# Extra rows of the big experts: spread by TensorE from SBUF instead of summed in memory

**Trace summary.** The page is one execution under the profiler, slowest core; times in us unless marked ns, Lnnn a source line. Parts: engine busy times, 40 slices in busy tenths (PEclk is TensorE's granted clock), DMA queues, the critical chain, the costliest instruction groups (busy, mean ns, idle before and its releaser), DMA issues.

```text
span 1462.8 us, 21694 instructions
## 1 busy us (share of the span) xinstructions
PE 1437.8 (98%) x8470; PEld 734.1 (50%) x8470; DVE 605.0 (41%) x1041; ACT 329.6 (23%) x478; POOL 90.2 (6%) x194
## 2 busy tenths in 40 slices
PE   9999999999999999999999999999999999999997
PEld 8878788888883433333333333333333333333333
DVE  4443665447256423343333334323343233334327
ACT  6164777336130101011010101101111010101113
POOL 0011110000000000000000000000000000000000
PEclk9999999999999999999999999999999999999999
DMA  9011153323539999999999999999999999999995
GB/s 352 4 59 58 58 202 115 134 101 116 227 134 356 363 409 398 411 397 408 405 407 405 400 408 404 408 410 401 410 408 411 407 408 410 398 409 407 408 414 224
DMA packets 96411, 463.15 MB, mean 317 GB/s; under 512 B 8369, under 2 KB 8402, under 8 KB 63602
## 3 DMA queue, kind: packets, MB, share of 16 engines
q1 hardware_dynamic: 91442, 451.92, 77.9%
q0 software_dynamic: 3328, 9.44, 2.3%
q10 hardware_dynamic: 1600, 1.21, 0.3%
HBM read 456.26 MB, written 7.34 MB: 317 GB/s over the span
## 4 chain that ended last, share of the span: by engine, by line
PE 85%; DMA 12%; DVE 1%; ACT 1%; issue 0%; SPq 0%; DVEq 0%; POOLq 0%; ACTq 0%
PE psum L1186 26%; PE psum L694 18%; PE psum L1262 12%; DMA ring<-in_w_gu 11%; PE psum L1194 8%; PE psum L1154 4%; PE psum L1271 3%; PE psum L1245 2%; PE psum L920 2%; PE psum L878 2%; PE psum L734 2%; PE psum L1145 1%; PE psum L1031 1%; PE psum L866 1%; PE psum L891 1%; PE psum L1165 0%
## 5 line engine op out<-in xcount | busy, mean ns | idle before, releaser
L1186 PE MATMUL psum<-ring,MIX 128*64 128x512 f32 x2048 | 459.8, 598 | 6.3 <-DMA ring<-in_w_gu 5.9
L1186 PEld LDWEIGHTS psum<-ring,MIX 128*64 128x64 f32 x2048 | 140.9, 137 | 294.1 <-issue 289.8
L2410 DVE TENSOR_TENSOR X<-X,psum 128x1024 f32<-128x1024 f32 x60 | 73.3, 1222 | 262.5 <-PE psum L1154 245.2
L694 PE MATMUL psum<-ring_split,H_hi 128*128 128x512 f32 (+1 forms) x448 | 131.1, 377 | 0.3 <-DVE VGb L1873 0.3
L1262 PE MATMUL psum<-ring,RGb 128*64 128x512 f32 x512 | 120.0, 601 | 0.0
L1194 PE MATMUL psum<-ring,MIX 128*32 128x512 f32 x1024 | 119.4, 597 | 0.0
L1262 PE MATMUL psum<-ring,A 128*64 128x512 f32 x512 | 117.6, 599 | 0.3 <-DVE X L2410 0.3
L1708 ACT ACTIVATE y_hi<-psum,KDb 64x512 fp32r<-64x512 f32 x62 | 42.3, 682 | 296.4 <-PE psum L1262 296.0
L2397 DVE TENSOR_SCALAR H<-psum,KDb 16x256 f32<-16x256 f32 x64 | 30.5, 477 | 161.9 <-PE psum L1262 161.2
L694 PEld LDWEIGHTS psum<-ring_split,H_hi 128*128 128x128 f32 x448 | 81.4, 189 | 15.2 <-DVE VGb L1873 0.6
L1694 ACT ACTIVATE VGb<-psum 128x1024 f32<-128x1024 f32 x16 | 16.4, 1026 | 298.0 <-PE psum L1186 298.0
(11 more groups left out here) (356 smaller groups left out, 1707.7 us busy)
## 6 DMA issues: line engine op xcount, KB each, us to landing
ring<-in_w_gu SPq DMA_DIRECT2D x128, 2048.0 KB, 22.2
ring<-in_w_down SPq DMA_DIRECT2D x128, 1024.0 KB, 21.1
ring<-in_w_in SPq DMA_DIRECT2D x4, 2048.0 KB, 8.6
ring<-in_w_out SPq DMA_DIRECT2D x2, 2048.0 KB, 7.6
ring<-in_w_mk SPq DMA_DIRECT2D x2, 2048.0 KB, 7.9
ring<-in_w_mv SPq DMA_DIRECT2D x2, 2048.0 KB, 8.1
ring<-in_w_mq SPq DMA_DIRECT2D x2, 2048.0 KB, 7.6
ring<-in_w_mo SPq DMA_DIRECT2D x2, 2048.0 KB, 8.2
```

Source lines behind the costliest of these rows:

```text
L694: ins = mm(dst, lhsT=lhs(a, k), rhs=rhs(b, k), start=n == 0 and j == 0, stop=n == KT - 1 and j == 2)
L1186: last = mm(psum[h:h + CS, SET[b][u], :], lhsT=xs[b][:, k, 0:CS], rhs=gu_w(c)[:, k2, a:a + 512], start=k == 0, stop=k == KT - 1)
L2410: v.tensor_tensor(X[:, i, :], X[:, i, :], psum[:, 6:8, :].rearrange("p a b -> p (a b)"), ALU.add)\
```

**Old kernel.**

- median of 3 runs: 1462.07 us (1462.05 to 1462.85)
- profiled execution: 1464.48 us, span 1462.8 us
- TensorE busy: 1437.8 us (98%)
- VectorE / ScalarE / GpSimd busy: 605.0 / 329.6 / 90.2 us
- DMA: 463.15 MB, 398 to 414 GB/s in most slices of the expert stage
- chain that ended last: PE 85%, DMA 12% (ring<-in_w_gu 11%)
- granted TensorE clock: 0.997

**Task.**

```python
def expert_block(args):
    xb, e = args
    gu = xb @ w_gu[e] + b_gu[e]              # 1024 -> 2048
    gate, lin = gu[:, :D_EXPERT], gu[:, D_EXPERT:]
    gate = jnp.minimum(gate, SWIGLU_LIMIT)
    lin = jnp.clip(lin, -SWIGLU_LIMIT, SWIGLU_LIMIT)
    act = (lin + 1.0) * (gate * jax.nn.sigmoid(SWIGLU_ALPHA * gate))
    return act @ w_down[e] + b_down[e]       # 1024 -> 1024

ys = lax.map(expert_block, (xs, block_expert)).reshape(M, D) * slot_w[:, None]
out = jax.ops.segment_sum(ys, slot_tok, num_segments=N + 1)[:N]
...
return rmsnorm(x, g_final)
```

**Modification.** The extra rows of a big item stay in SBUF. The 16 columns of the extra rows are doubled in the array's 32-column quarters, so that PSUM holds two copies of each extra row; VectorE turns the first into the rounded rows and the second into what the rounding left, in `y_ex` (128 rows: four quarters of 32). `spread_extra` brings them to the tokens by products of 64 rows each, two for a tile of tokens. The sum in memory goes away, with its zeroing, its scatters, its load and its four additions. Tiles 0 and 1 are spread in one run after chunk 2, tile 1 in banks of its own, and tile 3 after the down products. The products of the first item's extra rows are done in the last run. The gains of the last norm are loaded behind the last weights.

```diff
-            sp.wait_ge(s_zero, 1)
-            for i in range(TT):
-                sp.dma_start(acc_dram[i * P:(i + 1) * P, :], no_sums).then_inc(s_accinit, 16)
...
-            sp.dma_start(g_fin, g_final.rearrange("(a d) -> a d", a=1).broadcast_to([P, D])).then_inc(s_gfin, 16)
...
-                if c == 2:
-                    sp.wait_ge(s_scat, 16 * pairs + 16)
-                    for i in range(TT):
-                        sp.dma_start(sums_at_end[i], acc_dram[i * P:(i + 1) * P, :]).then_inc(s_x[i], 16)
                 sp.wait_ge(s_gused, 8 * pairs + 4 + c + 1)
                 sp.dma_start(last_down_w(c), down_rows(d, c)).then_inc(s_m[4 + c], 16)
+            sp.dma_start(g_fin, g_final.rearrange("(a d) -> a d", a=1).broadcast_to([P, D])).then_inc(s_gfin, 16)
...
+            SPREAD = ((6, 7), (3, 4), (6, 7), (6, 7))
...
-            def spread_tile(i, stop=True):
+            def spread_tile(i):
                 for half in range(2):
-                    last = spread_half(i, half, R[half], stop)
+                    spread_half(i, half, SPREAD[i][half])
+
+            def spread_extra(i, slots, y):
+                for half in range(2):
+                    at = slice(half * CS, half * CS + CS)
+                    last = mm(psum[:, SPREAD[i][half], :], lhsT=slots[at, i * P:(i + 1) * P], rhs=y[at, :],
+                              start=False, stop=True, skip_group_check=True)
                 return last
 
             def spread_bias(i):
                 for half in range(2):
-                    last = mm(psum[:, R[half], :], lhsT=bias_gates[:, i * P:(i + 1) * P],
-                              rhs=bias_rhs[:, half * 512:half * 512 + 512], start=False, stop=True)
+                    last = mm(psum[:, SPREAD[i][half], :], lhsT=bias_gates[:, i * P:(i + 1) * P],
+                              rhs=bias_rhs[:, half * 512:half * 512 + 512], start=False, stop=True,
+                              skip_group_check=True)
                 return last
 
-            def spread(i, bias):
-                last = spread_tile(i, stop=not bias)
-                if bias:
-                    last = spread_bias(i)
-                last.then_inc(s_rsc, 1)
+            def spread(tiles, bias):
+                for i in tiles:
+                    spread_tile(i)
+                for i in tiles:
+                    last = spread_extra(i, slot_ex, y_ex)
+                    if bias:
+                        spread_extra(i, slot_ex_first, y_ex_first)
+                        last = spread_bias(i)
+                    last.then_inc(s_rsc, 1)
...
-                        if c == 1:
+                        if c == 2:
                             pe.wait_ge(s_oh, t - 1)
                             pe.wait_ge(s_ylo, t - 1)
                             if bias:
                                 pe.wait_ge(s_bd, 16)
-                        if c >= 1:
-                            pe.wait_ge(s_radd, 2 * t - 6 + c)
+                            pe.wait_ge(s_ltt, t)
+                            pe.wait_ge(s_radd, 2 * t - 5)
+                        if c == 3:
+                            pe.wait_ge(s_radd, 2 * t - 3)
...
-                    if spreads and c >= 1:
-                        spread(c - 1, bias)
+                    if spreads and c == 2:
+                        spread((0, 1), bias)
+                    if spreads and c == 3:
+                        spread((2,), bias)
...
-                    before_half = tile_free if c == 0 else no_wait
+                    before_half = tile_free if c == 3 else no_wait
                     if not big:
                         last = down_main(b, c, down_w(c), Y, before_half)
                     elif c % 2 == 0:
-                        down_main(b, c, down_w(c), Y, before_half)
+                        down_main(b, c, down_w(c))
                         last = down_extra(b, c, extra_to)
                     else:
                         down_extra(b, c, extra_to)
                         last = down_main(b, c, down_w(c))
                     last.then_inc(s_dused, 1)
-                    if spreads and c == 0:
-                        spread(3, False)
+                if spreads:
+                    spread((3,), False)
...
+                act.wait_ge(s_rsc, 4 * i)
...
+                    turned = [psum[:, BANK[b] + u, 0:4 * C].rearrange("p (k c) -> p k c", k=4) for u in range(2)]
                     for u in range(2):
-                        ins = v.tensor_tensor(xs[b][:, 4 * u:4 * u + 4, 0:C],
-                                              psum[:, BANK[b] + u, 0:4 * C].rearrange("p (k c) -> p k c", k=4),
-                                              gains[:, 4 * u:4 * u + 4, :].broadcast_to([P, 4, C]), ALU.mult)
+                        v.tensor_tensor(xs[b][:, 4 * u:4 * u + 4, 0:C], turned[u],
+                                        gains[:, 4 * u:4 * u + 4, :].broadcast_to([P, 4, C]), ALU.mult)
+                        ins = v.tensor_tensor(xs[b][:, 4 * u:4 * u + 4, C:CP], turned[u][:, :, CS:C],
+                                              gains[:, 4 * u:4 * u + 4, :].broadcast_to([P, 4, C - CS]), ALU.mult)
...
+            def slot_tokens_extra(b, to):
+                return v.tensor_scalar(to[:, :], iota_tok, extra_tok[b], None, ALU.is_equal)
...
-                    if not isinstance(t, int):
-                        dve.wait_ge(s_scat, 8 * t + 8)
-                    elif t > 0:
-                        dve.wait_ge(s_scat, 16 * t)
+                    v.tensor_scalar(y_ex_hi[:, :], psum[:, extra, 0:256], extra_gate_2[b], None, ALU.mult)\
+                        .then_inc(s_yexhi, 1)
+                    dve.wait_ge(s_yexhi, extras)
                     for q in range(4):
-                        ins = v.tensor_scalar(y_extra[:, q * 256:q * 256 + 256], psum[CX * q:CX * q + C - CS, extra, 0:256],
-                                              extra_gate[b][0:C - CS, :], None, ALU.mult)
+                        at = slice(CX * q, CX * q + CX)
+                        ins = v.scalar_tensor_tensor(y_ex[at, (q % 2) * 256:(q % 2) * 256 + 256],
+                                                     psum[at, extra, 0:256], extra_gate[b][at, :],
+                                                     y_ex_hi[at, :].bitcast(F32), ALU.mult, ALU.subtract)
...
-            for i in range(TT):
-                dve.wait_ge(s_x[i], 48)
-                dve.wait_ge(s_radd, 2 * t + 1)
-                v.tensor_tensor(X[:, i, :], X[:, i, :], sums_at_end[i], ALU.add).then_inc(s_radd, 1)
...
-            def rows_add(n, col):
-
-                pool.wait_ge(s_yrow, n + 1)
-                g.tensor_copy(scatter_idx, extra_row[:, bass.ds(col, 1)]).then_inc(s_sidx, 1)
-                pool.wait_ge(s_accinit, 16 * TT)
-                pool.wait_ge(s_sidx, n + 1)
-                g.indirect_dma_start(out=acc_dram[:, :],
-                                     out_offset=bass.IndirectOffsetOnAxis(scatter_idx, 0),
-                                     in_=y_extra, in_offset=None, compute_op=ALU.add).then_inc(s_scat, 16)
```

More of the change, by code:

```diff
@@ L42 @@
 COLS = MAX_ITEMS
-PADS = C
 LIMIT = 7.0
@@ L165, in build @@
     rows_dram = nc.dram_tensor("rows_scratch", [T, D], F32).ap()
-    acc_dram = nc.dram_tensor("acc_scratch", [T + PADS, D], F32).ap()
     with ExitStack() as ctx:
@@ L194, in build @@
         KDb = sb("KDb", [P, 1024])
-        tab_at = nc.sbuf_base
         w_glr_r = sb("w_glr_split", [P, KT, 32], F32R)
@@ L260, in build @@
         onehot = pick_rhs[:, :, 0:E]
-        in_slot = [a[:, 384 * b:384 * b + K * C].rearrange("p (n c) -> p n c", n=K)
+        in_slot = [a[:, K * CP * b:K * CP * (b + 1)].rearrange("p (n c) -> p n c", n=K)
                    for a in (VSb, RGb) for b in range(2)]
@@ L290, in build @@
         oh_over = RGb[:, 1536:2048].rearrange("p (n e) -> p n e", n=16)
[L291 to L295, removed]
+        over_slot = RGb[:, 0:16 * CP].rearrange("p (n c) -> p n c", n=16)
+        acc_f = KDb[0:CP, COLS:2 * COLS]
+        src_row = KDb[0:CP, 3 * COLS:4 * COLS].bitcast(I32)
         item_expert = KDb[:, 320:320 + MAX_ITEMS].bitcast(I32)
@@ L299, in build @@
         gather_idx = KDb[0:C, 449:450].bitcast(I32)
-        scatter_idx = KDb[0:C - CS, 450:451].bitcast(I32)
-        col_row = [KDb[:, 600 + 4 * n:604 + 4 * n] for n in range(2)]
-        gate_col, tok_col, extra_gate = [[a[:, n:n + 1] for a in col_row] for n in range(3)]
+        second_copy = KDb[:, 450:451]
+        col_row = [KDb[:, 600 + 5 * n:605 + 5 * n] for n in range(2)]
+        gate_col, tok_col, extra_gate, extra_gate_2, extra_tok = [[a[:, n:n + 1] for a in col_row] for n in range(5)]
+        tab = KDb[:, 616:616 + 5 * COLS].rearrange("p (e q) -> p e q", e=COLS)
         bias_col = [KDb[:, 456 + 16 * n:472 + 16 * n] for n in range(2)]
-        iota_c = KDb[:, 488:488 + C]
-        bonus = KDb[:, 568:600]
+        iota_c = KDb[:, 488:488 + CP]
+        bonus = KDb[:, 944:976]
```

(116 more changed lines are left out.)

**After the run.** Run time stayed within half a per cent, up by 0.49%.

The changed kernel takes 1469.67 us (median of 5, 1468.43 to 1470.56) against 1462.45 us before (median of 5). The ratio is 1.0049, interval [1.0038, 1.006]: slower by half a per cent.

The account below looks back on a forecast made before the run. TensorE bounds early pairs, weight transfers late ones. With overlap, 11 us more on TensorE, 6 to 9 us of late waits returned and 2 to 3 us added at the end make about 5 us slower: 1467 us, range 1458 to 1482.

Parts of the forecast that it names:

- Two limits that lie close together: Expert stage: TensorE alone sets 62.06 us a pair up to about 985 us, later weight waits make it 63.60 us.
- a lead in the ring: Gate and up weights: a lead hides transfers slower by about 1.5 us a pair for the first half.
- the relief at the low end: Transfers: removing the scatter of extra rows frees 0.3 to 0.85 us a pair, leaving about 62.8 to 63.3 us.
- the estimate by packets: Scatter queue: at one packet per gathered row, the scatter takes 13 us, against 4 us by bytes.
- the two halves of 64 rows overlap: Spread on TensorE: eight added products cost 0.95 us a pair if the halves overlap, 1.9 us one by one.
- The joined runs: Spread on TensorE: one run fewer gives back about 0.2 us a pair.
- The sixteen products of the last spread: Last spread: sixteen further products with the longer routing copies add 2 to 3 us.
- The strongest way to the other side: Late half: scatter cost transfers more than its bytes, waits vanish, halves overlap fully, giving 1457 us; chance of faster 0.17.

**Why the prediction was right, and which terms were off.**

**The main cause.** The change makes the kernel slower because it puts products of 64 rows on TensorE, which then sets the pace of the whole expert stage. With the products alone taken out, the changed kernel took 1461.63 us, the same as the kernel before on that chip (ratio 0.9994, interval [0.9984, 1.0005]); with them it takes 1469.67 us. VectorE's added work and the missing sum in memory were the same in both, so they are not the cause. The products cost TensorE 1.53 us of each of 15 pairs (62.91 us a pair with them, 61.38 us without), 23 us in all, and sixteen more stand in the last item; only 8 us of that are seen. The rest hides behind a second limit, below. All else that the change does made TensorE's pair shorter, from 62.06 us to 61.38 us.

**Two limits that lie close together.** The prediction said that TensorE sets the pace early at 62.06 us a pair and the weights late at 63.60 us, with a lead in the ring hiding the slower weights at first. The runs bear this out, with 63.43 us as the mean of the late pairs before; the 63.60 us was a single pair. The prediction put the change of limits at about 985 us; there the transfer begins which the chain waits for, and TensorE's first wait on a weight ends at 1008.95 us. Without the products, TensorE takes 61.38 us a pair; its first wait on a weight ends at 879.21 us, and late pairs take 63.30 us. In the kernel before without its scatter TensorE takes 62.06 us, the first weight that the chain waits for lands at 1085.77 us, and late pairs take 63.25 us.

The size of the lead can be estimated from these rows: the pairs from the first one to the first wait, times what the weights are slower by in each, give 10 to 11 us in all three kernels (without the products 5.7 x 1.92 us, before 7.7 x 1.37 us, before without the scatter 8.9 x 1.19 us). With 62.91 us a pair TensorE is still faster than the 63.25 to 63.30 us of the weights, but by 0.34 to 0.39 us only, and some 14 pairs use up about 5 us of that lead. So no wait on weights comes before the end: the chain has DMA at 0%, and a weight lands 16.1 us after its issue instead of 22.2 us. The late waits of the kernel before, some 7 us by its pairs (1346.00 us against 531.93 + 13 x 62.06 = 1338.7 us), are therefore saved. They are saved because TensorE grew slower, and not because the weights came faster: without the products and the scatter the late pairs still take 63.30 us.

**The transfers: the relief at the low end.** The prediction gave the scatter 0.3 to 0.85 us of transfer time a pair and expected the transfers at 62.8 to 63.3 us. They came out at 63.25 and 63.30 us, the slow end of that. The share of the scatter's queue fell from 2.3% to 1.9% of the span, about 6 us in 16 scatters, and the packets by 512, where the estimate by packets had taken 1280: it had counted one packet for each of 2048 gathered rows, and the gathers alone have 2816. With the scatter alone taken out of the kernel before, late pairs took 63.25 us, against 63.43 us with it: 0.2 us, seen in single traces. The time was 1461.27 us against 1461.87 us, interval [0.998, 1.0], a difference that cannot be told from none.

**The products: overlap right, their price too low.** The prediction took eight products to cost 0.95 us a pair if the two halves of 64 rows overlap and 1.9 us if they do not. They overlap: the two products of a couple start together, while with both in the same rows four last 1.12 us instead of 0.66 us, a pair takes 63.83 us, and the kernel 1483.79 us. But the price is 1.53 us. The term that was missing is the change of shape, which the prediction put at nothing. The three runs of a pair are longer by 0.66, 0.33 and 0.53 us than without the products, 1.52 us, where four couples at a step of 0.23 us make 0.92 us. The other 0.6 us is found where TensorE goes into the products of 64 rows and out of them. When four of these were made to follow one another in the same rows, the first step was 0.33 us, the next two 0.23 us, and the step out of them 0.32 us; the 128-row products likewise need 0.33 us for their first step and 0.23 us after it. In the changed kernel every couple stands next to such a change, so none has the step of 0.23 us. The 0.32 us from the last 128-row product into the first couple is no added cost in the first two runs, since what followed there without the products came after 0.32 to 0.33 us too.

The page "TensorEngine Tiling (Array Packing)" of the Trainium skill, section "Key Properties", says that tiles of the array can run in parallel and that changing the tiling mode drains the engine. The trace agrees with the first, as the two products of a couple start 0.004 us apart, and fits the second by the steps of 0.32 to 0.33 us at a change of shape against 0.23 us.

**The joined runs: their gain too small.** The prediction let one run fewer give back 0.2 us a pair. With the runs separate again and in their old places, a pair took 63.65 us instead of 62.91 us and the kernel 1479.31 us. So the order of the runs gives back 0.74 us a pair: 0.39 us in the runs themselves, and 0.34 us in the float32 products, which two runs no longer break in the middle (7.16 and 7.20 us in pieces, 7.01 us each whole).

**The sum.** The mechanism was right, and the closeness of the number is in part luck. Two misses on TensorE nearly cancel: the products were 0.58 us a pair dearer and the order of the runs gave back 0.54 us more than forecast, so that 0.75 us a pair was forecast (0.95 less 0.2) and 62.91 - 62.06 = 0.85 us came. Hence the forecast of 1467 us for 1469.67 us, in the right direction and inside 1458 to 1482 us. The sixteen products of the last spread were forecast at 2 to 3 us together with longer routing copies. The last item from its gate and up products to the end of its spread takes 31.06 us instead of 28.28 us, 2.8 us more, and the rest to the end takes the same time.

Not foreseen was that the first pair starts 2.5 us earlier. The last product of the routing stretch does start later on TensorE, at 435.50 us instead of 434.68 us. But the first gathered rows are there by then, while the kernel before waited 1.54 us for them, so that TensorE begins with these rows at 435.61 us instead of 436.49 us, 0.9 us earlier. Why the rows came earlier was not tried. The other 1.6 us belong to the one trace of the kernel before: after that wait the granted clock was 0.50 from 437.39 to 440.80 us, and 24 products that take 4.6 us at a clock of 1.00 took 6.2 us. In the kernel before without its scatter the wait lasted 0.43 us, the clock stayed at 1.00 there, and the first pair starts at 530.38 us instead of 531.93 us.

The terms add up to the 4.0 us between the two traces (3.8 + 2.7 - 2.5). The medians differ by 7.2 us; the slow stretch may be a reason why the trace of the kernel before lies 2.0 us above its median, but the other executions have no trace that would show it.

**The strongest way to the other side** was that the scatter held up the weights and its removal would bring 1457 us. It fails at both steps: without the scatter the late pairs still take 63.25 us, and without the products the kernel still waits for them and ends at 1461.63 us.

**What to carry to other kernels.**

Where an engine and the transfers lie within a few per cent of each other, price each limit by itself before a change moves work between them, and estimate the lead that hides the slower one. Here the work that left the transfers was worth less than 1 us. The work that went to TensorE cost 23 us in the pairs, and about two thirds of it hid in the slack that the slower weights had left. Count a small product by the distance between starts in its real place, and count the change into its shape and out of it as a term of its own: here that was 0.6 us of 1.53 us a pair. Joining short runs of another shape can be worth more than the run's own overhead, since the stream that it broke gains as well.

**What the runs showed of the hardware.**

- The stream of weights held 63.25 to 63.43 us a pair (25.2 MB of weights) in three kernels whose TensorE alone would take 61.4 or 62.1 us, with 398 to 414 GB/s in most slices of the pages. The page "HBM Reference" of the Trainium skill, section "Specifications (TRN2)", gives about 425 GB/s for a core that streams alone; this case's slices stay below that.
- Two 64-row products in different rows of the array and different banks start 0.004 us apart and run as one; in the same rows, also with different banks, they start 0.23 or 0.33 us apart.
- The first product after a change of shape was followed by the next at 0.33 us instead of 0.23 us, with 64 rows and with 128 rows alike, and the step out to another shape took 0.32 to 0.33 us. A couple of products between two such changes cost 0.43 us.
- A break of a stream of float32 products by a short run of others costs the stream itself 0.15 to 0.19 us, beside the run.
- The granted clock fell to 0.50 for 3.41 us in the trace of the kernel before, from 0.9 us after the end of a 1.54 us wait of TensorE, and stayed at 1.00 there in the trace without the scatter, where the wait was 0.43 us. Eight products of 128 columns and sixteen of 512 took 1.6 us longer at the lower level.
